# Turning modulation rows into columns once per group of chunks, in a two-block transformer kernel

## The edit

Columns are no longer turned after each chunk. The chunks of a group (`TURNED`) are summed on `mrow`: the weights of `silu(c)` are placed so that chunk `c` lands on partitions 32k+2c and 32k+2c+1, with zeros on the others of the 32. The first of a group is copied, the others are added by VectorE, and the last is turned with four matmuls 24 columns wide. There are seven groups for 24 chunks. Chunks 9 and 11 of layer 1 move from the transitions `ffn` and `end` into pairs of the first attention of block 2, which now carries 8 rows in its 12 pairs. In a pair the turn comes ahead of the row. Some splits of weights move in the programs of VectorE and ScalarE: at the end of block 1's attention, at the end of its last layer and in the transitions. GpSimd loads the context rows one product earlier, the constant `ones` is written later, and two `keep_clock` counts of the last layer change.

```diff
-        csil = sb("csil", [P, 8, 32])
-        fold = sb("fold", [P, 2])
+        csil = sb("csil", [P, 278])
+        fold = sb("fold", [P, 24])
...
-        MOD2 = [{"start": [0], "heads": [1], "pairs": {0: 2, 2: 3, 4: 4, 6: 5, 8: 6, 10: 7}, "ffn": [8, 9], "end": [10, 11]},
+        MOD2 = [{"start": [0], "heads": [1], "pairs": {0: 2, 1: 3, 3: 4, 4: 5, 6: 6, 7: 7, 9: 9, 10: 11}, "ffn": [8], "end": [10]},
...
+        TURNED = [[(0, 1, 2, 3), (4,), (5, 6, 7, 8, 9, 10), (11,)], [(0, 1, 2, 3, 4, 5, 6, 7, 9, 11), (8,), (10,)]]
+        LAST = {(l, g[-1]): (g[0], g[-1] + 1) for l in range(L) for g in TURNED[l]}
+        FIRST = {(l, g[0]) for l in range(L) for g in TURNED[l]}
+        BEHIND = {(l, c): b for l in range(L) for g in TURNED[l] for b, c in zip(g, g[1:])}
...
+                    if p - 1 in mods:
+                        modulation_col(l, mods[p - 1])
                     if p in mods:
                         modulation_row(l, mods[p])
-                    if p - 1 in mods:
-                        modulation_col(l, mods[p - 1])
...
-                        ins = mm(b[32 * k:32 * k + 32, :], csil[:, 4 * h + k, :], w[:, k, :], h == 0, h == 1)
+                        o = 22 + 32 * (4 * h + k) - 2 * c
+                        ins = mm(b[32 * k:32 * k + 32, :], csil[:, o:o + 32], w[:, k, :], h == 0, h == 1)
...
             def modulation_col(l, c, kind="V"):
 
+                if (l, c) not in LAST:
+                    return
...
-                    ins = mm(b[:, 2 * k:2 * k + 2], mrow[:, k * P:(k + 1) * P], fold[:, :])
+                    ins = mm(b[:, 24 * k:24 * k + 24], mrow[:, k * P:(k + 1) * P], fold[:, :])
...
-                to_features2(ph + ("ffn",), range(nt), MOD2[l]["ffn"], (0, 5) if last else (0, 6, 0, 2))
+                to_features2(ph + ("ffn",), range(nt), MOD2[l]["ffn"], (2, 1) if last else (0, 6, 0, 2))
...
-                ffn_products(gp, ("b1", l), SEQ, act1, (8, lambda: load_mix_rows(0)) if l == L - 1 else None)
+                ffn_products(gp, ("b1", l), SEQ, act1, (7, lambda: load_mix_rows(0)) if l == L - 1 else None)
...
-                v.tensor_copy(mrow[:, :], bank("V", "modrow", l, c)).then_inc(V_free, told("V_free", "modrow", l, c))
+                b = bank("V", "modrow", l, c)
+                if (l, c) in FIRST:
+                    v.tensor_copy(mrow[:, :], b).then_inc(V_free, told("V_free", "modrow", l, c))
+                    return
...
+                v.tensor_tensor(mrow[:, :], mrow[:, :], b, ALU.add).then_inc(V_free, told("V_free", "modrow", l, c))
...
                 for t in range(nt):
                     for h in range(1 if what == "out" else 0, 2):
+                        if (t, h) == (nt - 1, 1):
+                            splits_to(first, 0)
                         post_half(ph, what, stage_, t, h)
...
-                    norm(2)
-                    row(0)
-                    splits_to(first, 0)
-                    norm(3)
-                    row(1)
+                norm(nt - 2)
+                row(0)
+                norm(nt - 1)
...
                 attention(ph, units1, mla_columns, (first_piece[ph, "out", 0], (8,)))
+                splits_to(first_piece[ph, "out", 0], 1)
```

More of the change, by code:

```diff
@@ L121, in build @@
         ident = sb("ident", [P, P])
-        ones = sb("ones", [P, P])
         scr = sb("scr", [P, 9 * 512])
@@ L174, in build @@
         gq1 = w_at(18304, 2, ROPE)
+        ones = w_at(4352, P)
         qk = w_at(3200, NT, 16, MQK)
@@ L404, in build @@
         CONTEXT_AT = {11: 2, 13: 3}
-        MOD2 = [{"start": [0], "heads": [1], "pairs": {0: 2, 2: 3, 4: 4, 6: 5, 8: 6, 10: 7}, "ffn": [8, 9], "end": [10, 11]},
+        MOD2 = [{"start": [0], "heads": [1], "pairs": {0: 2, 1: 3, 3: 4, 4: 5, 6: 6, 7: 7, 9: 9, 10: 11}, "ffn": [8], "end": [10]},
                 {"start": [], "heads": [], "pairs": {}, "ffn": [], "end": []}]
+        TURNED = [[(0, 1, 2, 3), (4,), (5, 6, 7, 8, 9, 10), (11,)], [(0, 1, 2, 3, 4, 5, 6, 7, 9, 11), (8,), (10,)]]
+        LAST = {(l, g[-1]): (g[0], g[-1] + 1) for l in range(L) for g in TURNED[l]}
+        FIRST = {(l, g[0]) for l in range(L) for g in TURNED[l]}
+        BEHIND = {(l, c): b for l in range(L) for g in TURNED[l] for b, c in zip(g, g[1:])}
+        S_ROWS = {(0, 5), (1, 0)}
         HY = (2, 3, 4, 5, 0, 1)
@@ L811, in hyena_filter @@
                     pe.wait_ge(filter_abs, at("filter_abs", ph))
+                    pe.wait_ge(ones_written, at("ones_written", "late"))
                     accum(open_("V", ph, "hnorm")[:, 0:HYW],
@@ L1104, in load @@
                 gp.dma_start(o, i).then_inc(SEM[cat], mark(cat, *key, by=16))
-            gp.memset(ones[:, :], 1.0).then_inc(ones_written, mark("ones_written", "all"))
             gp.memset(ones33[:, :], 1.0).then_inc(ones_written, mark("ones_written", "all"))
@@ L1109, in _ @@
                 gp.memset(eps_col[:, i:i + 1], n * EPS).then_inc(ones_written, mark("ones_written", "all"))
-            gp.memset(csil[:, :, :], 0.0).then_inc(ones_written, mark("ones_written", "all"))
+            gp.memset(csil[:, :], 0.0).then_inc(ones_written, mark("ones_written", "all"))
             gp.memset(gmc[:, :, :], 1.0).then_inc(ones_written, mark("ones_written", "all"))
@@ L1161, in _ @@
                 if l == L - 1:
+                    gp.memset(ones[:, :], 1.0).then_inc(ones_written, mark("ones_written", "late"))
                     gp.wait_ge(V_free, at("V_free", ("b1", l), "out", 1, 1))
@@ L1339, in transition @@
                 normalise2(nph, nt - 2, xn4[:, nt - 2, :])
-                splits_to(first, 0)
+                if nt == 4:
+                    splits_to(first, 0)
                 normalise2(nph, nt - 1, xn4[:, nt - 1, :])
+                if nt == 2:
+                    splits_to(first, 0)
                 for c in cs[:-1]:
@@ L1398, in attention @@
                         heads(p - 2)
-                    if p in early[1]:
+                    if p < n and p in early[1]:
                         splits_to(early[0], p - early[1][0])
@@ L1422, in attention @@
                         split_out(u["dst"], b[:, 0:SEQ if u["nseg"] == 2 else P], "V_free", ph, "pv", 2 * p - 3)
+                    if p >= n and p in early[1]:
+                        splits_to(early[0], p - early[1][0])
                     for i in (2 * p, 2 * p + 1) if p < n else ():
@@ L1458, in modulation_step @@
                     return
-                if i:
-                    v.wait_ge(V_full, at("V_full", "modcol", l, cs[i - 1]))
                 if i < len(cs):
@@ L1468, in modulation_row @@
                 v.wait_ge(V_full, at("V_full", "modrow", l, c))
-                v.tensor_copy(mrow[:, :], bank("V", "modrow", l, c)).then_inc(V_free, told("V_free", "modrow", l, c))
+                b = bank("V", "modrow", l, c)
+                if (l, c) in FIRST:
+                    v.tensor_copy(mrow[:, :], b).then_inc(V_free, told("V_free", "modrow", l, c))
+                    return
+                kind = "S" if (l, BEHIND[l, c]) in S_ROWS else "V"
+                v.wait_ge(FREE[kind], at(kind + "_free", "modrow", l, BEHIND[l, c]))
+                v.tensor_tensor(mrow[:, :], mrow[:, :], b, ALU.add).then_inc(V_free, told("V_free", "modrow", l, c))
             def modulation_col(l, c):
+                if (l, c) not in LAST:
+                    return
+                a, z = LAST[l, c]
                 v.wait_ge(V_full, at("V_full", "modcol", l, c))
-                m = COL["b_mod_2"] + 48 * l + 4 * c
-                v.tensor_tensor(modc[:, l, :, 4 * c:4 * c + 4], bank("V", "modcol", l, c)[:, 0:8].rearrange("p (m v) -> p v m", v=2),
-                                colp[:, m:m + 4].unsqueeze(1).to_broadcast([P, 2, 4]), ALU.add).then_inc(V_free, told("V_free", "modcol", l, c))
+                m = COL["b_mod_2"] + 48 * l
+                v.tensor_tensor(modc[:, l, :, 4 * a:4 * z].rearrange("p v (c k) -> p v c k", k=4),
+                                bank("V", "modcol", l, c)[:, 0:96].rearrange("p (k c v) -> p v c k", k=4, v=2)[:, :, a:z, :],
+                                colp[:, m + 4 * a:m + 4 * z].rearrange("p (c k) -> p c k", k=4).unsqueeze(1).to_broadcast([P, 2, z - a, 4]),
+                                ALU.add).then_inc(V_free, told("V_free", "modcol", l, c))
             def hyena_filter(l, part):
@@ L1604, in _ @@
             v.wait_ge(ident_in, at("ident_in", "all"))
-            v.tensor_reduce(fold[:, :], ident[:, :].rearrange("p (j v) -> p v j", j=4)[:, 0:2, :], AX_X, ALU.add).then_inc(cond_pads, mark("cond_pads", "fold"))
+            v.tensor_reduce(fold[:, :], ident[:, :].rearrange("p (j v) -> p v j", j=4)[:, 0:24, :], AX_X, ALU.add).then_inc(cond_pads, mark("cond_pads", "fold"))
             for l in range(L):
@@ L1720, in _ @@
                     nph = ("b2", 0, "mix")
-                    splits_to(first_piece[ph, "down"] + 8, 0)
+                    splits_to(first_piece[ph, "down"] + 10, 0)
```

(6 more changed lines are left out.)

## The program it belongs to

```python
mod_x = (jax.nn.silu(c) @ w_mod[i] + b_mod[i])[:, None, :]
mod_c = (jax.nn.silu(c_ctx) @ w_mod[i] + b_mod[i])[None, None, :]
sh1, sc1, ga1, sh2, sc2, ga2 = jnp.split(mod_x, 6, axis=-1)
...
hx = rmsnorm_2(x, g_pre_mix[i]) * (1.0 + sc1) + sh1
...
x = x + ga1 * rmsnorm_2(mix_x, g_post_mix[i])
fx = rmsnorm_2(x, g_pre_ffn[i]) * (1.0 + sc2) + sh2
yx = conv_ffn_2(fx, w_up[i], w_ffn_conv[i], b_ffn_conv[i], w_down[i])
x = x + ga2 * rmsnorm_2(yx, g_post_ffn[i])
```

## The kernel as it stood

| | before |
|---|---|
| time, median of 3 runs | 1710.84 us (1708.39 to 1711.19) |
| the profiled execution's own time | 1714.32 us |
| its span | 1712.5 us |
| TensorE matmuls busy | 1643.1 us (96%) |
| VectorE busy | 1106.4 us (65%) |
| ScalarE busy | 835.2 us (49%) |
| HBM traffic over the span | 152 GB/s |

### Profiler output for the unedited kernel

The page is one execution under the profiler, slowest core; times in us unless marked ns, Lnnn a source line. Parts: engine busy times, 40 slices in busy tenths (PEclk is TensorE's granted clock), DMA queues, the critical chain, the costliest instruction groups (busy, mean ns, idle before and its releaser), DMA issues.

```text
span 1712.5 us, 22853 instructions
## 1 busy us (share of the span) xinstructions
PE 1643.1 (96%) x8638; PEld 1315.0 (77%) x8638; DVE 1106.4 (65%) x1820; ACT 835.2 (49%) x1524; POOL 263.8 (15%) x321
## 2 busy tenths in 40 slices
PE   8998999999999999999899999999999998999998
PEld 7767888887677888778657788888788695678886
DVE  5685899456858997555475654444433676669974
ACT  5555667455556665341254433333311543556753
POOL 2000111800002115300000001111362000001153
PEclk9999999999999999999999999999999998999999
DMA  8555766564569555442175543333232543146652
GB/s 269 162 185 174 213 191 185 185 200 162 185 209 271 162 164 184 161 143 81 50 262 157 150 122 99 99 98 99 78 120 98 148 130 99 50 118 191 193 178 96
DMA packets 267342, 262.00 MB, mean 153 GB/s; under 512 B 8965, under 2 KB 208937, under 8 KB 266594
## 3 DMA queue, kind: packets, MB, share of 16 engines
q1 hardware_dynamic: 262994, 246.15, 47.1%
q0 software_dynamic: 3952, 14.08, 2.4%
q10 hardware_dynamic: 288, 0.33, 0.1%
HBM read 259.39 MB, written 1.13 MB: 152 GB/s over the span
## 4 chain that ended last, share of the span: by engine, by line
PE 81%; DVE 9%; ACT 3%; DMA 2%; issue 2%; SPq 1%; POOL 1%; DVEq 0%; ACTq 0%; POOLq 0%
PE psv L566 60%; PE pss L566 18%; PE pss L616 2%; DVE wL L1259 2%; DMA ring<-in_w_up 1%; ACT scr L2065 1%; SPq L1036 1%; PE psv L616 1%; DVE scr L1448 1%; SPq L1055 1%; POOL hHL L1086 1%; DVE scr L1447 1%; ACT scr L1914 0%; DMA W<-mix_scratch 0%; ACT wH L1914 0%
## 5 line engine op out<-in xcount | busy, mean ns | idle before, releaser
L566 PE MATMUL psv<-hHL,wH 128*128 128x512 f32 (+1 forms) x1952 | 639.9, 390 | 2.8 <-DVE wL L1259 2.8
L1259 DVE TENSOR_TENSOR wL<-ring,wH 128x1024 fp32r<-128x1024 f32 (+2 forms) x364 | 449.6, 1239 | 252.7 <-ACT wH L1914 249.3
L1914 ACT ACTIVATE wH<-ring 128x1024 fp32r<-128x1024 f32 (+2 forms) x364 | 376.8, 1040 | 298.1 <-PE psv L566 281.5
L566 PE MATMUL psv<-hHL,wL 128*128 128x256 f32 (+1 forms) x1504 | 465.2, 309 | 0.0
L566 PEld LDWEIGHTS psv<-hHL,wH 128*128 128x128 f32 x1952 | 363.7, 188 | 86.7 <-DVE wL L1259 6.3
L566 PE MATMUL psv<-wH,hHL 128*128 128x512 f32 (+2 forms) x936 | 320.6, 391 | 17.2 <-DVE hHL L1266 6.6
L566 PEld LDWEIGHTS psv<-hHL,wL 128*128 128x128 f32 x1504 | 283.8, 189 | 15.9
L566 PE MATMUL pss<-wH,hHL 128*128 128x512 f32 (+3 forms) x808 | 273.0, 383 | 0.0
L566 PEld LDWEIGHTS psv<-wH,hHL 128*128 128x128 f32 x936 | 176.9, 190 | 61.2 <-DVE wL L1259 12.8
L566 PE MATMUL psv<-wL,hHL 128*128 128x512 f32 (+2 forms) x468 | 180.7, 386 | 0.0
L1074 POOL TENSOR_TENSOR W<-scr 128x256 f32<-128x256 f32 (+1 forms) x88 | 82.7, 940 | 595.4 <-ACT scr L2124 595.4
(11 more groups left out here) (266 smaller groups left out, 1692.2 us busy)
## 6 DMA issues: line engine op xcount, KB each, us to landing
ring<-in_w_up SPq DMA_DIRECT2D x176, 512.0 KB, 5.2
ring<-in_w_mod SPq DMA_DIRECT2D x96, 512.0 KB, 4.8
ring<-in_w_down SPq DMA_DIRECT2D x88, 512.0 KB, 4.4
ring<-in_w_in SPq DMA_DIRECT2D x52, 512.0 KB, 4.6
ring<-in_w_out SPq DMA_DIRECT2D x32, 512.0 KB, 4.7
ring<-in_w_in SPq DMA_DIRECT2D x8, 384.0 KB, 5.5
W<-gate_scratch POOLq DMA_DIRECT2D x3, 1024.0 KB, 5.1
ring<-in_w_in SPq DMA_DIRECT2D x8, 288.0 KB, 6.9
```

The costliest lines, as they stand in the source:

```text
L566: return pe.matmul(o, a, b, start=start, stop=stop, skip_group_check=True)
L1259: v.tensor_tensor(lo, raw, hi.bitcast(F32), ALU.subtract).then_inc(piece_split, told("piece_split", p))
L1914: return ac.activation(o, i, ACT.Copy)
```

## Expected

TensorE, busy for 96% of the span, was taken to bound the kernel. The terms -8 + 3.7 - 9 - 2 summed to -15 us, giving 1696 us, with 8 chances in 10 between 1688 and 1705 us.

## Timing with the edit

Change in run time: -2.4%.

The changed kernel takes 1672.37 us (median of 4 runs, 1671.27 to 1673.09) against 1711.01 us before: 38.6 us less, a ratio of 0.9764 with a 95% interval of 0.9746 to 0.9782. The predicted 1696 us (1688 to 1705) had the direction, and less than half of the size.

What follows compares the result with a forecast made beforehand.

Steps and rivals of the forecast that it cites:

- Turns in attention pairs: Attention pairs: 12 of the 17 removed turns, 0.88 us each, counted at three quarters: 12 x 0.65 = -8 us.
- Two rows into attention pairs: Pairs of block 2's first layer: two rows move in, each taking TensorE 1.9 us: +3.7 us.
- The transitions: After the output projection and at the layer's end: half the rows, waits and turns, 6.2 and 5.0 us; -9 us counted.
- Reordered splits: Reordered splits, together with the turns at the starts and the heads: -2 us.
- one slow turn: Transition after the output projection: a turn of 1.87 us that already runs slowly, counted within its 6.2 us.
- The way to the other side: Normalisation sets both transitions, VectorE the attention pairs; turns were only filler: about 1714.5 us; slower by over 0.2%: 0.04.

## Afterwards

### Why the prediction was wrong in size

The kernel got 38.6 us faster; 15 us were forecast. The main cause is not the grouping of the turns. It is that the sequences at the ends of stages no longer hold TensorE: two modulation rows left the transitions, and with them the ring of weights (14.5 us), and the splits and loads at the ends came in another order (15.6 us). With every chunk turned by itself again, and all else changed, the kernel still took 1679.2 us against 1711.4 us. With only the turns grouped it took 1702.5 us; with the two rows moved as well 1688.0 us; with the new order too 1672.4 us. Two terms of the sum were too small: the transitions, and above all the reordered splits.

- **Turns in attention pairs: 12 at three quarters of 0.88 us, 8 us.** About right, and a little high. With only the turns grouped, the three attentions that lost these 12 turns were 1.9, 3.2 and 0.8 us shorter: 5.9 us. With every chunk turned in the changed kernel, 14 turns stood again in them, and they were 1.9, 1.9 and 3.7 us longer: 7.5 us, or 0.54 us a turn. The whole grouping gave 8.9 us when made alone and 6.8 us when made last.
- **Two rows into attention pairs: +3.7 us.** Priced too high. With the groups already made, moving the rows lengthened that attention from 57.9 to 59.4 us, 1.5 us; under the new order it was 2.2 us. They went in part into waits that the missing turns had left: TensorE's waits there for ScalarE's exponentials fell from 3.0 to 1.4 us.
- **The transitions: 11.2 us seen, 9 us counted, as part would come back as a wait for normalisation.** The mechanism was right: the weights of two rows fill the four slots of the ring, the feed-forward's weights were requested only at 969.11 us, ScalarE's split waited 4.53 us for them, and the last tile's sum, the row copy and TensorE waited behind it. A second row product that takes nothing from the ring left the kernel at 1689.0 us beside 1688.0 us, so TensorE's row product was not the main cost. The size failed twice: the two transitions went from 22.3 and 21.0 us to 14.1 and 13.7 us, 15.5 us. The 2.2 us discounted for normalisation did not come back: TensorE has no wait in either transition after. And the filler matmuls behind the waits, which the sum left out, ran mostly at half clock before: 5.04 and 4.40 us in place of 2.84 us each, another 3.8 us.
- **Reordered splits: a share of 2 us, together with the turns at the starts and heads.** This is the largest miss: the order gave 15.6 us. The profile before showed the waits, 3.42 us at the first attention's end and 2.40 us at the end of block 1, but they were not read one by one. With the order undone, the ends of block 1's two attentions took 2.4 and 1.5 us more, the end of block 1 3.7 us, and the stretch from the last attention's end 1.5 us. The stages right behind the first three, each with half clock near its start, took another 1.4, 1.6 and 2.9 us. Which of the order's edits gave how much was not measured.
- **The clock was in no term of the sum but one slow turn.** Half-clock time fell from 68.0 to 29.7 us. A matmul of 512 columns took 0.63 us behind a wait and 0.39 us elsewhere, so a wait at the end of a stage is paid a second time behind it. After the first attention 6.8 us at half clock went with the wait; right behind the end of block 1, 3.4 us. By the Trainium skill, page "TensorE: Matmul & The Clock Gate", section "Terms", the penalty is the throttled time times the share of the clock that is held back: half of 38.3 us, an estimate of 19.1 us by that page of the Trainium skill. The trace agrees where it can be taken alone: with filler matmuls in the wait at the end of block 1's second attention 3.4 us at half clock went, and the stretch behind it fell from 45.4 to 43.8 us, 1.6 us.
- **The way to the other side, about 1714.5 us with normalisation setting both transitions and VectorE the attention pairs.** Not seen in any run.

The three parts do not simply add. With the two rows put back under the new order, the kernel took 1702.5 us, no less than under the old order: the split that stands earlier then waits 8.86 us for weights that the ring can't hold yet, TensorE runs 20.5 and 17.1 us at half clock, and the transitions grow to 31.8 and 31.0 us, which eats what the order gives at the other ends.

### What to carry to other kernels

In a kernel whose main engine is busy 96% of the time, read each wait at the ends of stages for itself, with the slower matmuls behind it, before pricing the work removed in the middle. When work moves out of a stage, ask what it held, here all four slots of a prefetch ring, and not only how long the engine worked on it. Filler that stands behind a wait, in place of inside it, comes when the clock has already fallen, and costs its slow time too: 5.04 us here for what takes 2.84 us at full clock. An early instruction in an in-order queue is a gain only if its input is there: the same early split helped with the rows out and stalled two transitions with them in.

### What the runs showed of the hardware

- **Half clock followed an idle TensorE here, and filler inside the wait prevented it.** Where TensorE waited 3.42 us at the end of block 1's first attention, the granted clock was 0.69 over 5.5 us around the end of that wait, and with 3.29 us of filler matmuls in the wait it was 1.00, with the projection starting no later in its stage. The Trainium skill, page "TensorE: Matmul & The Clock Gate", section "What's actually happening", says that "the default state is throttled, and activity releases the throttle"; by that the filler is the activity, and this pair of runs agrees.
- **A waiting instruction stops its whole engine's queue.** With only the turns grouped, ScalarE's sum for the last tile needed only the residual, and ran only after the split had waited 9.99 us for its transfer. The Trainium skill, page "TensorE: Matmul & The Clock Gate", section "Architectural detail: the array is 16× 32×32, not 1× 128×128", calls ScalarE's and VectorE's queues strict FIFO; the trace agrees, with the row copy behind the split coming 8 us too late for TensorE.
- **Not explained.** The last feed-forward ran at one of two paces without any wait in the profile. The last one took 140.7 us before and 140.2 us with the rows back in the transitions, and 137.8 to 138.4 us in the other six traces. The matmul starts differ by a few ns each. Up to 2.8 us of the result sit there. Another 2.3 us, a part of what the filler at the attentions' ends gained, fell in the first feed-forward, also without a wait. No run tells what sets the pace.
